# 47 TensorE instructions fewer ahead of the expert loop of a one-core decoder-layer step

## The chip, the core and the metric

The kernel runs on one core of one Trainium2 chip, as one program. Five engines take part, each with its own instruction stream: TensorE (PE in the profile; its weight loads are listed as PEld), VectorE (DVE), ScalarE (ACT), GpSimd (POOL) and SyncE (SP), which issues most of the DMAs. The engines order themselves by semaphores: an instruction that finishes adds to one, and a wait holds an engine's stream until a semaphore has reached a value. The metric is the device time of one execution in microseconds; lower is better.

## What is computed

One inference step of a decoder layer, in fp32, for a prompt of 256 tokens and 8 sequences of 4 new tokens (288 tokens in all, width 1024). Cut to what matters:

```
z      = rmsnorm(x) @ w_in                 # 7 column blocks of 512
ret_o  = chunked retention (4 heads)       # prompt chunks, and a recurrent state per sequence
moba_o = block-sparse attention (8 heads)  # 2048 cached keys per sequence, paged, top 3 of 8 blocks + own
h      = x + concat(ret_o gated, moba_o) @ w_out
y      = h + sum over top-4-of-32 experts: gate * (swiglu(tok @ w_gate_up + b) @ w_down + b)
out    = rmsnorm(y)                        # and the new keys, values and states
```

The weights of the 32 experts are 12.6 MB each, 402.7 MB together, and all of them are read, whatever the tokens choose.

## The kernel before

**Two stretches.** The TensorE program (the function under `block.tensor`) has a straight part and then a loop. The straight part, 5,630 instructions, does everything up to the router: the transposes of the inputs, the seven blocks of the input projection (`prompt_part(b, tile)` for the prompt's two token tiles, `sample_part(b)` for the new tokens), the scores of the cached keys (`k_unit`, woven into `prompt_part`), attention over the cached values in 16 sets (`value_set(n)`, two for each sequence), prompt attention, retention, the output projection, the router and the ranks. Then `with pe.Fori(0, PAIRS // 3)` runs five times over a body of three expert pairs (`pair`), and `last_pair` does the sixteenth pair in straight code again, followed by a branch over code for overfull experts and by `combine_last`.

**The expert weights.** A ring of nine 2 MB slots holds them (`RING = 9`). The SP queue issues one 2 MB load per slot (`load_turn`, `load_part`, line 2068): the first nine in the straight part, as the memory under each slot comes free, and every later one when `w_used` says that TensorE has finished with the slot. TensorE waits for `wt_in[slot]` ahead of the 16 matmuls (32 passes of the array) that read a slot: lines 985 (gate and up), 1016 (down), and 1036 and 1052 in the last pair.

**Waits on TensorE.** A ring of two PSUM banks passes results to ScalarE (`A`: `a_full`, `a_empty`) and another to VectorE (`V`: `d_full`, `d_empty`). Before a bank is written again, `ring.wait_empty(pe)` waits until its last contents were read. Since ScalarE and VectorE empty the banks in order, a wait for the n-th emptying covers every earlier one. The code also waits by name for single results, as `pe.wait_ge(a_empty, pt_done[g, half])` in `value_set`. In the program that runs, the first wait ahead of a matmul is carried by that matmul's weight load; further ones become wait instructions of their own (EVENT_SEMAPHORE), up to two waits in each. So a wait that goes takes an instruction with it only where it was not the one that the matmul carries, and not where it shared an instruction with a wait that stays.

**Warming.** `stay_awake(bank, times)` runs matmuls whose results nobody reads, 128x512 in fp32, each two passes of the array with a weight load for each: four instructions.

**Order at the start.** VectorE first empties the transposed gains (line 1435), then turns the page table into row numbers (line 1461), from which GpSimd gathers the cached keys; VectorE transposes each gathered unit (line 1481), and TensorE scores it. The transposed queries of the new tokens (line 1487) come from `sample_part(0)` (line 491).

Of the kernel before, what the change touches and what calls it, by code (L numbers as in the profile page):

```python
# [169 lines left out]
def build_kernel(nc, t, table, outs):  # L170

    with ExitStack() as ctx:
        def sem(name):
            return ctx.enter_context(nc.semaphore(name))

        ncols = table["late"][0]
        late_cols = sum(c for _, c in table.values()) - ncols
        WORDS = 53184
        arena = ctx.enter_context(nc.sbuf_tensor("arena", [P, WORDS], F32))
# [50 lines left out]
        def v_raw(n):  # L230
            home = KV + 4096 * (n % 3) if n % 3 < 2 else 12288 if n < 6 else 0
            return at(home, 8, 512)
# [33 lines left out]
        def pt_sb(g, half):  # L266

            return at(PT_AT[g][half], 8, P)
# [105 lines left out]
        win_in = [sem(f"win_in{i}") for i in range(3)]  # L374
# [7 lines left out]
        a_full, a_empty, d_full, d_empty = map(sem, ("a_full", "a_empty", "d_full", "d_empty"))  # L382
# [5 lines left out]
        soft_bias, probs_ready, own_probs = map(sem, ("soft_bias", "probs_ready", "own_probs"))  # L388
# [3 lines left out]
        mvs_ready, mk_stored, mv_stored = map(sem, ("mvs_ready", "mk_stored", "mv_stored"))  # L392
# [44 lines left out]
        def _(pe):  # L437
            A = Ring((0, 1), a_full, a_empty)
            V = Ring((2, 3), d_full, d_empty)
            mm, tr = nc.tensor.matmul, nc.tensor.transpose  # L440

            def transposes(ring, blocks, rows=P):

                ring.wait_empty(pe)
                b = ring.bank()
                col = 0
                for src in blocks:
                    m = src.shape[1]
                    last = tr(psum[0:m, b, col:col + rows], src, ident[0:rows, 0:rows])  # L449
                    col += rows  # L450
                return ring.filled(last)

            def evacuated(marks):
                for ring, n in marks:
                    pe.wait_ge(ring.empty, n)
# [4 lines left out]
            def stay_awake(bank, times):  # L460

                for _ in range(times):
                    mm(psum[:, bank, :].rearrange("p (a b) -> p a b", a=4), ident,
                       ident.unsqueeze(1).broadcast_to([P, 4, P]), start=True, stop=True)

            pe.wait_ge(consts_in, 16)
            stay_awake(5, 2)
            pe.wait_ge(gains_in, 64)
            V.wait_empty(pe)
            tr(psum[:, V.bank(), 0:20], gain_in[0:20, :], ident[0:20, 0:20])  # L470
# [12 lines left out]
            pe.wait_ge(d_empty, V.n)  # L483
            def sample_part(b):

                pe.wait_ge(win_in[b % 3], 16 * (b // 3 + 1))
                w = win[:, b % 3]
                A.wait_empty(pe)
                for k in range(KC):
                    for j in range(4):  # L490
                        last = mm(psum[NS * j:NS * (j + 1), A.bank(), 0:P],
                                  h_t[:, k, LP:TOK], w[:, k, j * P:(j + 1) * P],
                                  start=k == 0, stop=k == KC - 1)
                return A.filled(last)

            def k_unit(u):

                g, n = u // PAGES, u % PAGES
                bank = (4, 6)[u // 4 % 2]
                pe.wait_ge(k_trans, u + 1)  # L500
                if u == 0:
                    pe.wait_ge(qk_ready, 1)
                if u % 4 == 0 and u >= 8:
                    pe.wait_ge(s_evac, u // 4 - 1)
                kt = kt_sb[:, u % 2, :].rearrange("p (e t) -> p e t", e=16)
                for x in range(4):
                    for c in range(4):
                        last = mm(psum[NS * c:NS * (c + 1), bank, P * (n % 4):P * (n % 4 + 1)],  # L508
                                  qk[:, g, 4 * c + x, :], kt[:, 4 * c + x, :],
                                  start=x == 0, stop=x == 3)  # L510
                last.then_inc(k_scored, 1)

            def prompt_part(b, tile, amid=None):

                units = UNITS_IN[2 * b + tile]
                first = sum(UNITS_IN[0:2 * b + tile])
                pe.wait_ge(win_in[b % 3], 16 * (b // 3 + 1))
                w = win[:, b % 3]
                A.wait_empty(pe)
                bank = A.bank()  # L520
                for k in range(KC):
                    last = mm(psum[:, bank, :], h_t[:, k, tile * P:(tile + 1) * P],  # L522
                              w[:, k, :], start=k == 0, stop=k == KC - 1)
                    if k == KC - 1:
                        n = A.filled(last)
                    for u in range(first + units * k // KC, first + units * (k + 1) // KC):
                        k_unit(u)
                    if k == 3 and amid is not None:
                        value_set(amid)
                return n  # L530
# [6 lines left out]
            q_bank = A.bank()  # L537
            stay_awake(5, 2)
            mark["q_sample"] = (a_full, sample_part(0), q_bank)
            prompt_part(0, 0)  # L540
            mq = prompt_part(0, 1)
            mark["block0"] = (a_full, A.n)
            prompt_part(1, 0)
            prompt_part(1, 1)
            mk = sample_part(1)
            mark["block1"] = (a_full, A.n)
            mark["z1"] = [(a_empty, mk)]
# [8 lines left out]
            for g in range(2):  # L556
                for c in range(4):
                    last = mm(psum[NS * c:NS * (c + 1), 5, NS * g:NS * (g + 1)],
                              q_own[:, g, c, :], mk_t[:, c, LP:TOK], start=True, stop=True)
            last.then_inc(own_full, 1)  # L560
            mv = sample_part(2)
            mark["block2"] = (a_full, A.n)
            mark["z2"] = [(a_empty, mv)]
# [10 lines left out]

            def p_transposes(g, part):

                pe.wait_ge(probs_ready, g + 1)
                half, r0 = part // 2, 4 * (part % 2)
                n = transposes(A, [s_raw[:, g, 1024 * half + r:1024 * (half + 1):8] for r in range(r0, r0 + 4)])
                pt_done[g, half] = n  # L580

            pt_done, own_done, summed = {}, {}, {}
# [11 lines left out]
            def value_set(n):  # L594

                seq, half = n // 2, n % 2
                g, s = seq // 4, seq % 4
                bank = 6 + seq % 2
                if half == 0:
                    if seq < 2:  # L600
                        pe.wait_ge(s_evac, 8)
                    else:
                        pe.wait_ge(o_evac[seq % 2], seq // 2)
                    pe.wait_ge(d_empty, own_done[g])
                    pe.wait_ge(mvs_ready, 1)
                    mm(psum[0:NS, bank, :], pt_own[0:NS, g, s::4], mv_s[0:NS, :],
                       start=True, stop=False, skip_group_check=True)
                pe.wait_ge(a_empty, pt_done[g, half])
                pe.wait_ge(v_in[n % 3], 16 * (n // 3 + 1))
                pt = pt_sb(g, half)  # L610
                for r in range(8):
                    j = r % 4
                    last = mm(psum[NS * j:NS * (j + 1), bank, :], pt[:, r, s::4], v_raw(n)[:, r, :],  # L613
                              start=half == 0 and 0 < r < 4, stop=half == 1 and r >= 4, skip_group_check=True)
                last.then_inc(v_used, 1)
# [20 lines left out]
            n_rv = sample_part(5)  # L636
            mark["block5"] = (a_full, A.n)
            mark["z5"] = [(a_empty, n_rv)]
            p_transposes(0, 0)
            p_transposes(0, 1)  # L640
            own_transposes(0)
            for u in range(6):
                V.wait_empty(pe)
                heads = HEADS0[4 * u:4 * u + 4] if u < 2 else HEADS1[2 * (u - 2):2 * (u - 2) + 2]
                for n, h in enumerate(heads):
                    r = 64 * (h % 2)
                    tile, w = (0, P) if u < 2 else (1, LP)
# [4 lines left out]
            p_transposes(0, 2)  # L652
            p_transposes(0, 3)
            value_set(0)
            value_set(1)
            prompt_part(6, 0, 2)
            value_set(3)
# [9 lines left out]
            value_set(6)  # L667
            pe.wait_ge(a_empty, A.n)
            pe.wait_ge(d_empty, V.n)
            pe.wait_ge(a_empty, mv)  # L670
            for half, ring in ((0, A), (1, V)):
                ring.wait_empty(pe)
                b = ring.bank()
# [10 lines left out]
                                  pt_prompt[:, n1 + 1, :], start=False, stop=True)  # L684
                ring.filled(last)
            mark["prompt_o"] = [(A.full, A.n), (V.full, V.n)]
            prompt_mix = [(A, A.n), (V, V.n)]
            value_set(7)
            p_transposes(1, 0)
            p_transposes(1, 1)  # L690
# [3 lines left out]
            rt = []  # L694
# [10 lines left out]
            rt.append((V, transposes(V, [q_dec[0:NS, 1, c, :] for c in range(4)], NS)))  # L705
            mark["ret_t"] = [(A.full, A.n), (V.full, V.n)]
            value_set(9)
            evacuated(rt)

            sc = []  # L710
            for tile in range(3):
# [7 lines left out]
            mark["sc"] = (d_full, sc[2])  # L719

            pe.wait_ge(kdec_ready, 1)
            pe.wait_ge(a_empty, n_rv)
            for tile, ring in ((0, A), (1, V)):
                ring.wait_empty(pe)
                for h in range(RH):
# [70 lines left out]


            attention, retention = range(4, 8), range(4)
            evacuated(prompt_mix)
            pe.wait_ge(win_in[1], 16 * 3)  # L800
            sample_state(0)
            output_part(0, 0, 4, attention)
# [1374 lines left out]
```

## Time and profile before

| | us |
|---|---|
| median of 3 runs | 1259.18 (1256.39 to 1262.52) |
| the profiled execution, its own time | 1259.91 |
| its span, first to last instruction | 1258.1 |
| TensorE busy | 1210.4 (96%) |
| VectorE, ScalarE busy | 389.9, 233.9 |
| mean granted TensorE clock | 0.984 of full speed |
| bytes moved | 501.23 MB, 398 GB/s over the span |

A page of the profile gives busy time by engine, the span in 40 slices, the DMA queues, the chain of work that ended last (followed back from the last instruction, at each step to whatever released it), and the costliest groups of instructions. Matmuls are pipelined and their ends are modelled, so a busy TensorE need not be the limit. In the chain, "issue" is time in which the engine waited for nothing that the profile shows. In views of stretches, PEclk is the granted clock as a share of 2.4 GHz (0.50 is 1.2 GHz), and a DMA share of 1.00 means that all 16 DMA engines were busy throughout. Instructions reach an engine by DMA too: the profile lists these as a queue of the kind "instruction".

### The profile page before, as it was taken

The page shows a single profiled execution, that of the slowest core. Times are in us where ns is not written, and L with a number is a line of the kernel's source. Part 1 is how long each engine was busy: PE and PEld are TensorE (multiplying, and loading weights), DVE is VectorE, ACT ScalarE, POOL GpSimd, SP SyncE. Part 2 cuts the span into 40 slices and gives each one's busy share as a digit, 9 for nine tenths or more (in the row PEclk, how much of TensorE's full clock was granted, in tenths as well). Part 3 has the DMA queues.
Part 4 walks back from the last instruction along what each step waited for, and adds up shares of the span by engine and source line. Part 5 has one row for each costly group of instructions (what it writes and reads, how often), then busy time and mean ns, then how long its engine had stood idle before and what let it go on. Part 6 is the DMA issues. An engine that isn't in the chain of part 4 may idle for free.

```text
span 1258.1 us, 17284 instructions
## 1 busy us (share of the span) xinstructions
PE 1210.4 (96%) x7266; PEld 516.2 (41%) x7266; DVE 389.9 (31%) x559; ACT 233.9 (19%) x529; POOL 68.0 (5%) x69
## 2 busy tenths in 40 slices
PE   6999999999999999999999999999999999999997
PEld 3455444535543434343443434343443434343332
DVE  4999964454321111111221111111121111111112
ACT  3021153304111111010212112010112111110103
POOL 2222102230000000000000000000000000000000
PEclk8999999989899999999999999999999999999999
DMA  9999879989799999999999999999999999999993
GB/s 341 375 366 361 334 277 381 379 323 390 304 417 429 428 427 426 428 428 426 429 426 427 427 427 429 427 426 428 427 428 427 428 427 425 430 427 427 427 428 149
DMA packets 49870, 501.23 MB, mean 398 GB/s; under 512 B 5640, under 2 KB 6304, under 8 KB 18944
## 3 DMA queue, kind: packets, MB, share of 16 engines
q1 hardware_dynamic: 42272, 430.56, 82.0%
q0 software_dynamic: 7520, 69.47, 14.0%
q8 instruction: 68, 1.11, 0.4%
q14 instruction: 10, 0.08, 0.0%
HBM read 495.29 MB, written 4.72 MB: 397 GB/s over the span
## 4 chain that ended last, share of the span: by engine, by line
PE 70%; DMA 16%; DVE 8%; issue 5%; ACT 1%; SPq 0%; DVEq 0%; ACTq 0%; POOLq 0%
PE psum L985 27%; PE psum L1016 15%; DMA arena<-w_gate_up 12%; PE psum L895 6%; DVE arena L1481 6%; PE psum L913 3%; DMA arena<-w_down 3%; PE psum L522 2%; PE psum L901 2%; PE psum L925 2%; PE psum L613 2%; PE psum L738 2%; PE psum L932 1%; PE psum L449 1%; PE psum L1052 1%
## 5 line engine op out<-in xcount | busy, mean ns | idle before, releaser
L985 PE MATMUL psum<-arena 128*64 128x512 f32 x1920 | 423.4, 597 | 7.7 <-DMA arena<-w_gate_up 7.3
L985 PEld LDWEIGHTS psum<-arena 128*64 128x64 f32 x1920 | 136.4, 138 | 291.5 <-issue 273.8
L1818 DVE TENSOR_SCALAR arena<-psum 128x512 f32<-128x512 f32 x32 | 22.2, 692 | 683.4 <-PE psum L985 644.1
L1016 PE MATMUL psum<-arena 128*64 128x512 f32 x960 | 212.6, 595 | 0.0
L1136 ACT ACTIVATE arena<-psum 128x512 f32<-128x512 f32 (+3 forms) x188 | 95.5, 511 | 350.9 <-PE psum L1016 170.7
L1481 DVE STREAM_TRANSPOSE arena<-arena 128x2048 f32<-128x2048 f32 x32 | 121.2, 3939 | 3.4 <-PE psum L508 1.9
L1016 PEld LDWEIGHTS psum<-arena 128*64 128x64 f32 x960 | 66.2, 137 | 124.3 <-issue 122.5
L522 PE MATMUL psum<-arena 128*128 128x512 f32 x224 | 107.3, 616 | 0.5 <-ACT arena L1136 0.4
L1364 ACT ACTIVATE arena<-arena 128x512 f32<-128x512 f32 x30 | 18.9, 631 | 418.7 <-DVE arena L1818 418.7
L1136 ACT ACTIVATE arena<-psum,arena 128x128 f32<-128x128 f32 (+2 forms) x178 | 52.7, 395 | 189.9 <-PE psum L522 119.8
L895 PE MATMUL psum<-arena 128*128 128x128 f32 x512 | 78.7, 298 | 0.1
L895 PEld LDWEIGHTS psum<-arena 128*128 128x128 f32 x512 | 68.3, 204 | 16.4 <-issue 12.6
L913 PE MATMUL psum<-arena 128*128 128x512 f32 x128 | 63.6, 618 | 0.0
L522 PEld LDWEIGHTS psum<-arena 128*128 128x128 f32 x224 | 40.1, 192 | 46.9 <-issue 46.9
L1841 DVE TENSOR_TENSOR arena<-psum,arena 128x512 f32<-128x512 f32 (+1 forms) x80 | 48.0, 633 | 12.6 <-PE psum L913 12.6
L508 PE MATMUL psum<-arena 128*32 128x128 f32 x1024 | 35.4, 280 | 8.1 <-DVE arena L1500 5.2
L925 PE MATMUL psum<-arena 32*64 32x512 f32 x248 | 34.0, 617 | 8.8 <-issue 8.8
L508 PEld LDWEIGHTS psum<-arena 128*32 128x32 f32 x1024 | 26.7, 111 | 32.9 <-DVE arena L1481 17.1
L1954 POOL DMA_INDIRECT arena<-cache_k,arena x32 | 32.4, 1011 | 99.6 <-DVE arena L1481 91.0
L913 PEld LDWEIGHTS psum<-arena 128*128 128x128 f32 x128 | 21.7, 189 | 28.8 <-issue 23.6
L901 PE MATMUL psum<-arena 32*128 32x128 f32 x256 | 33.0, 335 | 0.0
L613 PE MATMUL psum<-arena 128*32 128x512 f32 x256 | 32.7, 633 | 0.0
(248 smaller groups left out, 717.6 us busy)
## 6 DMA issues: line engine op xcount, KB each, us to landing
arena<-w_gate_up SPq DMA_DIRECT2D x128, 2048.0 KB, 27.4
arena<-w_down SPq DMA_DIRECT2D x63, 2048.0 KB, 29.0
arena<-w_in SPq DMA_DIRECT2D x7, 2048.0 KB, 24.9
arena<-w_out SPq DMA_DIRECT2D x2, 2048.0 KB, 12.6
out<-arena SPq DMA_DIRECT2D x4, 512.0 KB, 3.9
out<-arena POOLq DMA_DIRECT2D x1, 2048.0 KB, 20.4
arena<-w_down SPq DMA_DIRECT2D x2, 1024.0 KB, 38.0
arena<-x_prompt SPq DMA_DIRECT2D x2, 512.0 KB, 5.3
```

The lines of the kernel that those rows point to most:

```text
L508: last = mm(psum[NS * c:NS * (c + 1), bank, P * (n % 4):P * (n % 4 + 1)], qk[:, g, 4 * c + x, :], kt[:, 4 * c + x, :], start=x == 0, stop= ...
L522: last = mm(psum[:, bank, :], h_t[:, k, tile * P:(tile + 1) * P], w[:, k, :], start=k == 0, stop=k == KC - 1)
L613: last = mm(psum[NS * j:NS * (j + 1), bank, :], pt[:, r, s::4], v_raw(n)[:, r, :], start=half == 0 and 0 < r < 4, stop=half == 1 and r >= ...
L895: mm(o, hn[:, tile, cols], sel[:, tile].rearrange("p a b -> p (a b)"), start=tile == 0, stop=False, skip_group_check=True)
L901: last = mm(o, hn[rows, 2, cols], sel[rows, 2].rearrange("p a b -> p (a b)"), start=False, stop=True, skip_group_check=True)
L913: last = mm(psum[:, 3 + half, :], sgt[:, P * tile:P * (tile + 1)], out2[:, 512 * half:512 * (half + 1)], start=True, stop=True)
L925: mm(psum[64 * g:64 * (g + 1), b, :], esel[E * b:E * (b + 1), e, :], bgu[E * b:E * (b + 1), g, :], start=True, stop=False, skip_group_chec ...
L985: last = mm(psum[64 * g:64 * (g + 1), b, :], xt[:, 2 * kk + m, lhs], gate_slot[slot][:, m, c:c + 512], start=False, stop=kk == 3 and m == ...
L1016: last = mm(psum[64 * g:64 * (g + 1), 2, :], at_sb[:, m, SLOTS * q:SLOTS * (q + 1)], down_slot[slot][:, m, 512 * g:512 * (g + 1)], start=q ...
L1136: return nc.scalar.activation(out, in_, ACT.Copy, scale=scale)
L1481: v.transpose(kt_sb[:, u % 2, :].rearrange("p (e b r) -> p r e b", e=16, b=32), k_raw[:, u % 4, :]).then_inc(k_trans, 1)
L1841: v.tensor_tensor(dst, got, dst, ALU.add).then_inc(comb_added, 1)
```

## The change

Waits on TensorE are taken out where another wait, earlier in its stream or beside it, already covers them; one warming matmul at the start is taken out. Nothing is changed on the other engines, in the loop or after it. All 47 instructions that go lie ahead of the loop, so its code, and all that follows, moves down by 47 instructions in TensorE's program.

```diff
             pe.wait_ge(consts_in, 16)
-            stay_awake(5, 2)
+            stay_awake(5, 1)
             pe.wait_ge(gains_in, 64)
...
             def sample_part(b):
-                pe.wait_ge(win_in[b % 3], 16 * (b // 3 + 1))
+                if b == 0:
+                    pe.wait_ge(win_in[0], 16)
...
             def prompt_part(b, tile, amid=None):
-                pe.wait_ge(win_in[b % 3], 16 * (b // 3 + 1))
+                if tile == 0 and b:
+                    pe.wait_ge(win_in[b % 3], 16 * (b // 3 + 1))
...
             def p_transposes(g, part):
-                pe.wait_ge(probs_ready, g + 1)
+                if part == 0:
+                    pe.wait_ge(probs_ready, g + 1)
...
             def value_set(n):
                 if half == 0:
-                    if seq < 2:
+                    if seq == 0:
                         pe.wait_ge(s_evac, 8)
-                    else:
+                        pe.wait_ge(mvs_ready, 1)
+                    elif seq >= 2:
                         pe.wait_ge(o_evac[seq % 2], seq // 2)
-                    pe.wait_ge(d_empty, own_done[g])
-                    pe.wait_ge(mvs_ready, 1)
+                    if s == 0:
+                        pe.wait_ge(d_empty, own_done[g])
                     mm(psum[0:NS, bank, :], pt_own[0:NS, g, s::4], mv_s[0:NS, :],
                        start=True, stop=False, skip_group_check=True)
-                pe.wait_ge(a_empty, pt_done[g, half])
+                if s == 0:
+                    pe.wait_ge(a_empty, pt_done[g, half])
                 pe.wait_ge(v_in[n % 3], 16 * (n // 3 + 1))
...
             pe.wait_ge(a_empty, A.n)
             pe.wait_ge(d_empty, V.n)
-            pe.wait_ge(a_empty, mv)
...
-            prompt_mix = [(A, A.n), (V, V.n)]
...
             value_set(9)
-            evacuated(rt)
+            evacuated(rt[-2:])
...
             pe.wait_ge(kdec_ready, 1)
-            pe.wait_ge(a_empty, n_rv)
...
-            evacuated(prompt_mix)
             pe.wait_ge(win_in[1], 16 * 3)
```

## Rows read from the trace of the kernel before

**Rows 1.** The page: span, and busy time of each engine.
```profile
span 1258.1 us, 17284 instructions
...
PE 1210.4 (96%) x7266; PEld 516.2 (41%) x7266; DVE 389.9 (31%) x559; ACT 233.9 (19%) x529; POOL 68.0 (5%) x69
```

**Rows 2.** Chain of waits from 940 us: start us, length us, what.
```profile
953.54 3.61 PE psum L985 x16
957.30 36.16 DMA arena<-w_gate_up
...
1194.74 36.52 DMA arena<-w_down
1231.30 3.65 PE psum L1052 x16
```

**Rows 3.** Stretches: us, busy (x count) PE, PEld, DVE, ACT, POOL; PEclk, DMA share, GB/s.
```profile
31.00:63.00 32.00, 31.92 (x319) 15.65 (x311) 32.00 (x9) 3.05 (x5) 8.02 (x8) 0.95 0.99 376
...
266.50:273.30 6.80, 6.80 (x20) 1.53 (x21) 0.69 (x1) 0.00 (x0) 2.70 (x2) 0.50 0.91 317
...
314.30:324.50 10.20, 9.65 (x44) 8.39 (x44) 6.44 (x26) 0.21 (x1) 0.00 (x0) 0.50 0.93 368
324.50:335.00 10.50, 10.20 (x61) 4.81 (x62) 2.98 (x8) 2.42 (x5) 0.00 (x0) 1.00 0.37 122
335.00:953.00 618.00, 611.15 (x3085) 242.30 (x3081) 109.75 (x187) 94.44 (x196) 0.00 (x0) 1.00 1.01 427
953.00:1240.00 287.00, 276.34 (x1357) 104.61 (x1351) 50.59 (x88) 41.54 (x83) 0.00 (x0) 0.99 0.99 420
```

**Rows 4.** TensorE, 160 to 200 us, chain of waits.
```profile
168.74 0.14 issue
...
171.72 0.04 issue
```

**Rows 5.** TensorE, 185 to 206 us, in order of time: start, length, line.
```profile
185.79 1.95 PE L613 MATMUL psum<-arena 128*32 128x512 f32 x16
187.67 3.70 PE L522 MATMUL psum<-arena 128*128 128x512 f32 x8
```

**Rows 6.** TensorE and its weight loads, 2 to 12 us, in order of time.
```profile
2.70 3.78 PE L463 MATMUL psum<-arena 128*128 128x512 f32 x4 [2.70 <-DMA arena<-shape_consts]
6.41 0.18 PEld L470 LDWEIGHTS psum<-arena 20*128 20x128 f32 x1 [1.50 <-DMA arena<-norm_g]
...
9.62 1.88 PE L463 MATMUL psum<-arena 128*128 128x512 f32 x4
```

**Rows 7.** TensorE and then VectorE, 19 to 30 us, in order of time.
```profile
19.11 2.71 PE L491 MATMUL psum<-arena 128*32 128x128 f32 x64
...
24.21 0.32 DVE L1487 STREAM_TRANSPOSE arena<-psum 128x128 f32<-128x128 f32 x1
```

**Rows 8.** One pass of the loop, as in rows 3.
```profile
497.60:667.50 169.90, 169.63 (x849) 66.87 (x849) 29.93 (x51) 24.55 (x52) 0.00 (x0) 0.99 1.01 428
```

**Rows 9.** Waits from 325 us: who waited for what: us in total, times, longest.
```profile
PE psum L925 <- issue: 8.8, 4, 2.4
```

**Rows 10.** Branches at the loop's end and after it: ns min/median/max, first and last start.
```profile
L1103 PEldq COMPARE_BRANCH  x5: 83/6189/6482, 491.4 to 1185.8; - x5
...
L1108 PEldq COMPARE_BRANCH  x1: 3560/3560/3560, 1242.0 to 1242.0; - x1
```

**Rows 11.** DMA queue of instructions, 0 to 327 us: packets, MB, share of 16 engines.
```profile
q8 instruction: 22, 0.36, 0.4%
```

**Rows 12.** The same, 492 to 664 us: one pass.
```profile
q8 instruction: 9, 0.15, 0.3%
```

**Rows 13.** The same, 492 to 494 us.
```profile
q8 instruction: 1, 0.02, 3.2%
```

**Rows 14.** The same, 495 to 497 us.
```profile
q8 instruction: 1, 0.02, 3.4%
```

**Rows 15.** The same, 1185 to 1189 us.
```profile
q8 instruction: 1, 0.02, 1.6%
```

## The prediction

> **What bounds the kernel now.** The page comes first: TensorE is busy for 96% of a span of 1258.1 us [rows 1], which looks like a kernel bound by TensorE. The stretches say otherwise for most of it. From 335 us on the DMA share is 1.01 at 427 GB/s, and it stays at 0.99 to the end of the loads [rows 3]: the 16 DMA engines are full for 900 us. TensorE is a little faster than they are. It draws down the nine slots filled ahead, and from 957 us on the chain of waits runs through the loads of expert weights, one stretch of 36 us after another, up to the last loads at 1231 us [rows 2]. So the end is set by three things: when the DMA engines become full, how long they need for the rest, and a tail of about 27 us after the load that TensorE takes up at 1231.30 us. When they become full is TensorE's doing: between 324.5 and 335 us the DMA share is only 0.37 [rows 3], because all slots are taken and the next load waits for the first slot that the loop gives back. An edit is thus worth what it takes off the path to the first slots of the loop, or off the DMA engines' work behind it. Time that TensorE gains within the loop it spends waiting for weights.
>
> **The wait instructions.** By the rule for waits (one rides on the matmul, the others go two by two), the instructions that go are: 14 in `sample_part` and `prompt_part` (6 and 8), 6 in `p_transposes`, 6 ahead of the first matmul of a sequence and 12 ahead of `pt` in `value_set`, 1 at `mv`, 3 at `evacuated(rt)`, none at `n_rv` (it shared an instruction) and 1 at `prompt_mix`: 43. The warming matmul makes four. That is the 47.
>
> What does one cost? It counts only where TensorE's array stands idle behind it. In the value sets it doesn't: the sixteen matmuls at 185.79 us end as the next eight start at 187.67, with no idle time shown between [rows 5], although wait instructions stand ahead of them; the sequencer issues them while the array works off its queue. Of the array's gaps between 150 us and the loop one has a removed instruction behind it, that of the second `p_transposes`: the bank is emptied at 168.74 us, and 0.14 us pass as "issue" before the transposes start, where a matmul that carries its own wait starts 0.04 us after its releaser [rows 4]. So 0.10 us on the path. The other 42 cost nothing. Ten lie before 149 us, where VectorE's transposes of the keys set the pace (32.00 of 32 us busy [rows 3]); 32 lie behind work in the array's queue. Without that cover each would cost the same 0.10 us, 4.3 us in all; that is the upper end of this term, its lower end is 0.
>
> **The warming matmul.** The first four passes start at 2.70 us and the last ends at 6.48, and the weight load for the first transpose of the gains starts at 6.41, released by the gains' DMA and not by the warming [rows 6]. Taking half of it out gives 0. Does it cost? That is rival C.
>
> **The loop's place.** This part has a term of its own. In the straight stretch TensorE issues 5,630 instructions while 22 packets of instructions of 16 KB arrive [rows 11]: 5630 / 22 = 256 for each, so code comes in blocks of 256. A pass of the loop is 849 weight loads, 849 matmuls [rows 8] and 48 others, 1,746 instructions, or six blocks and 210 instructions more. Yet a pass fetches 9 blocks [rows 12]: nothing stays from one pass to the next. The branch at the end takes 6.19 us (median), while one that is followed by a single fetch takes 3.56 us [rows 10]. During the loop's branch, issued at 491.4 us, two blocks come, one between 492 and 494 us and one between 495 and 497 [rows 13, 14]. In the last pass, where the branch at 1185.8 us isn't taken (83 ns), a block comes all the same [rows 10, 15]. So the first of the two is not the branch's target: it is the next block of the straight stream, called for because the branch lies shortly behind a block's beginning. The target is fetched only after it. How shortly? From need to use a fetch takes at most 3.56 us, in which TensorE gets through about 36 instructions (1,746 in 170 us). So the boundary lies 0 to 36 instructions ahead of the branch, and moved down by 47 the branch lies ahead of the boundary. Then the needless fetch goes from each of the four loop ends, and each branch should take about 3.6 us.
>
> On TensorE that removes most of 8.8 us of idle time in front of line 925, four times [rows 9]. Its worth at the end is nothing, since the DMA engines are full beside it [rows 3]. What counts is the fetch itself, as work of a DMA engine: 3.2% of 16 engines for 2 us are 1.02 us [rows 13]. Four fewer are 4.1 us of one engine's time. If loads were spread evenly around it, the end would move by 4.1 / 16 = 0.26 us. If all four had hit the engine that finishes last, by 4.1 us. I take 1.0, between the ends: a load counts as landed when its last engine is done, so a hold-up weighs more than a sixteenth, but successive fetches need not hit the same engine.
>
> The Trainium skill (Runtime: NRT & Kernel Launch, Instruction fetch mechanics) says that a taken branch whose target lies outside two blocks forces a fetch. By that rule every loop end pays one wherever the loop begins; this trace agrees as to the target's own fetch and shows a second that depends on the place. By the rule alone this term would be 0 instead of 1.0 us, which is rival A's time.
>
> **Sum.** -0.1 - 1.0 = -1.1 us: the profiled execution's 1259.91 us would become 1258.8. That execution lies 0.7 us above the median, so against the median the forecast is 1259.18 - 1.1 = **1258.1 us**.
>
> **Rivals.** *A, it doesn't do what it says about the loop.* If the sequencer reads ahead of what it issues, the boundary may lie just behind the branch now; moved, the loop would begin in the last instructions of a block, and each pass would fetch 9 blocks again. For it: I know the boundary only to some 36 instructions. Against: the fetch starts within 2.6 us of the branch. Then only 0.1 us is left: 1259.1 us.
>
> *B, TensorE is the limit of the loop after all.* Then the 8.8 us of idle time [rows 9] come off: 1259.18 - 0.1 - 8.8 = 1250.3 us. For it speaks the 96% of the page; against it a DMA share of 1.01 for 618 us and the chain through the loads after 957 us [rows 2, 3].
>
> *C, slower: the clock rises later at the start.* The same four passes take 3.78 us at 2.70 us, but 1.88 us at 9.62 us [rows 6]: the array starts at 1.2 GHz and soon has 2.4. With one warming matmul it may stay at 1.2 GHz longer. TensorE's place where this would count is `sample_part(0)`, which ends at 19.11 + 2.71 = 21.82 us, while VectorE takes it up at 24.21 [rows 7]: 2.4 us to spare. Two more warming groups and the transposes would have to run slow before it decides. The two groups at half clock cost 2 x (3.78 - 1.88) = 3.8 us, of which 1.4 are over the spare; with every later warming group and the transposes at half clock too it may be twice 3.8, or 5.2 over. VectorE then starts its chain of key transposes later by as much. I take 3.3, the middle: 1258.1 + 3.3 = 1261.4 us, slower than before. The Trainium skill (TensorE: Matmul & The Clock Gate, Why this matters for your kernels) advises to warm up with matmuls first, which speaks against taking one out; that the array starts at the lower clock, the trace shows, and what half the warming does no row shows.
>
> **How the numbers follow.** Forecast 0.72 (1258.1 us), A 0.13 (1259.1), B 0.04 (1250.3), C 0.11 (1261.4). One thing moves any of these cases. Two stretches of 6.8 and 10.2 us in front of the loop run at 1.2 GHz [rows 3], both on the path. The shorter, lost or found again in another execution, is worth up to half of it, 3.4 us. So the forecast's case reaches from 1258.1 - 3.4 = 1254.7 to 1258.1 + 3.4 = 1261.5. The fetches' upper end (4.1 instead of 1.0) gives 1255.0, the waits' (4.3 instead of 0.1) 1253.9; C's upper end gives 1263.3. I take 1253.9 to 1262.5, which leaves out B and the outer part of C, and with bad luck of the clock a little of the rest. A change within 0.5% (6.3 us) is about what a measurement can't tell from none. Below 1252.9 us lies B, and a little of the forecast's case with the clock's luck: 0.05. Above 1265.5 lies only C's upper end with bad luck: 0.03. Within: 0.92.
>
> **What would show it.** Right: 8 fetches in a pass instead of 9 and about 40 from 335 us on; loop branches of about 3.6 us; no idle time in front of line 925; TensorE's first waits for weights earlier than 953 us, by two pairs or so; DMA share still 1.01; the gap at 168.74 us down to 0.04. Wrong: branches of 6 us or more (A), or a DMA share under 1 in the loop (B), or `sample_part(0)` ending after 24.2 us (C). The prediction falls altogether if the loop takes its first slots back at another time than now for a reason that is in none of these, such as a wait whose cover arrives later than the wait did.

## The result: 6 us faster, just below the range

The changed kernel takes 1253.08 us (median of five, 1248.71 to 1253.93) against 1259.18 us before: a ratio of 0.9946 with a 95% interval of 0.9921 to 0.997, or 3.8 to 9.9 us less. Run once more beside the last experiments it took 1251.23 us, ratio 0.9935 [0.9919, 0.9952]. Medians and ratios here and below leave out two executions at a clearly lower granted clock, one of the kernel before (1283.03 us at 0.94) and one of the kernel with five more matmuls (1575.77 us at 0.75). The forecast was 1258.1 us with a range down to 1253.9; the sign was right, the size was not.

The page of the changed kernel's profiled execution (1253.93 us): span, busy time of TensorE and its neighbours, and the queue of instructions (packets, MB, share of 16 engines).

```profile
span 1252.1 us, 17237 instructions
...
PE 1209.7 (97%) x7264; PEld 516.7 (41%) x7264; DVE 390.3 (31%) x559; ACT 234.0 (19%) x529; POOL 68.0 (5%) x69
...
q8 instruction: 32, 0.52, 0.2%
```

TensorE's busy time is what it was [rows 1], so TensorE has no less to do. What has shrunk is the queue of instructions: 32 packets in the whole kernel, where before 22 came ahead of the loop and 9 in a single pass [rows 11, 12]. The same queue by stretches, 0 to 327, 322 to 492 (the first pass) and 664 to 1250 us:

```profile
q8 instruction: 22, 0.36, 0.4%
```
```profile
q8 instruction: 7, 0.11, 0.3%
```
```profile
q8 instruction: 4, 0.07, 0.0%
```

Between 492 and 664 us, and in each later pass until 1184 us, the view has no row for this queue at all: passes two to five fetch nothing. The branch at the loop's end (line 1103 before, 1104 now), ns min/median/max:

```profile
L1104 PEldq COMPARE_BRANCH  x5: 83/215/236, 492.1 to 1179.7; - x5
```

Its median was 6189 ns before [rows 10]. The waits of TensorE from 325 us on (who waited for what: us, times, longest):

```profile
PE psum L986 <- DMA arena<-w_gate_up: 11.7, 17, 1.2
PE psum L958 <- issue: 2.5, 1, 2.5
PE psum L1053 <- DMA arena<-w_down: 0.9, 2, 0.5
PE psum L1037 <- DMA arena<-w_gate_up: 0.4, 1, 0.4
```

The 8.8 us that stood in front of line 925 [rows 9] are gone from the list. The chain of waits (start us, us, what), and the stretches as in rows 3, show who limits the loop:

```profile
837.30 35.50 DMA arena<-w_gate_up
895.14 36.39 DMA arena<-w_gate_up
...
1188.65 36.51 DMA arena<-w_down
1225.20 3.65 PE psum L1053 x16
```
```profile
335.00:837.00 502.00, 502.00 (x2541) 199.29 (x2539) 89.80 (x153) 78.93 (x162) 0.00 (x0) 1.00 1.01 427
837.00:1235.00 398.00, 384.97 (x1905) 147.13 (x1903) 70.56 (x122) 57.05 (x116) 0.00 (x0) 1.00 1.00 425
```

As before the DMA engines are full throughout, and the chain goes into the loads at 837 us instead of 957 [rows 2]. The chain's last w_down is taken up at 1225.20 us, 6.1 us earlier than before.

So the gain can be placed. The first load into a slot that the loop gives back is issued at 333.25 us (332.56 before): 0.7 us later. The two lines, before and changed:

```profile
332.56 0.35 SPq L2068 DMA_DIRECT2D arena<-w_gate_up  x1
```
```profile
333.25 0.35 SPq L2069 DMA_DIRECT2D arena<-w_gate_up  x1
```

From there to the landing of the last w_down in the chain (1188.65 + 36.51 = 1225.16; before 1194.74 + 36.52 = 1231.26) it is 891.9 us instead of 898.7: 6.8 less. From there to the end of the span it is 26.9 us instead of 26.8. The sum, 0.7 - 6.8 + 0.1 = -6.0 us, is the difference of the two profiled executions (1259.91 and 1253.93). Everything gained is gained in the loop, which the edit doesn't touch. The 891.9 and 898.7 are called the loop's time below.

### The profile page after: what moved, and what is told of

The parts are those of the page before. It is cut to its first block, busy times and chain, and to the rows that moved or that the text cites. A ratio compares the mean times of both kernels' runs of the same rounds, so it can differ in the third digit from the quotient of the medians.

```text
span 1252.1 us, 17237 instructions
## 1 busy us (share of the span) xinstructions
PE 1209.7 (97%) x7264; PEld 516.7 (41%) x7264; DVE 390.3 (31%) x559; ACT 234.0 (19%) x529; POOL 68.0 (5%) x69
## 2 busy tenths in 40 slices
DMA packets 49834, 500.64 MB, mean 400 GB/s; under 512 B 5640, under 2 KB 6304, under 8 KB 18944
## 4 chain that ended last, share of the span: by engine, by line
PE 66%; DMA 21%; DVE 8%; issue 4%; ACT 1%; SPq 0%; DVEq 0%; ACTq 0%
PE psum L986 23%; DMA arena<-w_gate_up 17%; PE psum L1017 13%; PE psum L896 6%; DVE arena L1482 5%; DMA arena<-w_down 3%; PE psum L524 3%; PE psum L914 3%; PE psum L902 2%; PE psum L926 2%; PE psum L618 2%; PE psum L740 2%; PE psum L449 1%; PE psum L933 1%; PE psum L1053 1%
```

## Experiments

Three theories. *P*, the loop's place: at its new address it touches one block of 256 instructions fewer, TensorE keeps it from pass to pass, and the DMA engines are rid of 36 fetches. *W*: the removed waits and the warming are the gain. *B*, the prediction's rival: TensorE limits the loop and no longer stands idle at its ends.

The pads of the first two kernels, and of a later one, are instructions that add to a semaphore nobody waits for, spread over the first ten calls of `prompt_part`:

```
             units = UNITS_IN[2 * b + tile]
+            if b < 5:
+                for _ in range(PADS[2 * b + tile]):
+                    pe.sem_inc(pad, 1)
```

**The new waits at the old address.** The changed kernel with 47 pads.

> The waits and the warming of the changed kernel, the loop's address of the kernel before: 47 semaphore instructions that nobody waits for stand on TensorE in the first ten prompt_part calls, where TensorE waits for VectorE anyway. Theory P (the loop's place decides: at the old address it spans eight blocks of 256 and every pass fetches it again): 68 fetches of instructions on the page, loop branches of about 6.2 us, TensorE's first wait for weights in the chain at about 957 us again, and 1259.2 us, up to 1260.3 because the clock at the start still rises late. Theory W (the removed waits and the warming are themselves the gain): 1253 us as after, whatever the fetches do. Theory B (the gain is TensorE's idle time at the loop's ends): 1259 us too, so this run doesn't tell P from B.

1260.52 us, ratio 1.0012 [1.0, 1.0025]: the whole gain is gone, though every removed wait is still out. The queue of instructions, the branch and the chain's last load:

```profile
q8 instruction: 68, 1.11, 0.4%
```
```profile
L1108 PEldq COMPARE_BRANCH  x5: 83/6134/6314, 492.9 to 1187.7; - x5
```
```profile
1196.66 36.56 DMA arena<-w_down
1233.26 3.65 PE psum L1057 x16
```

The first load is issued at 334.01 us, so the loop takes 1233.22 - 334.01 = 899.2 us, as before the change. This is against W.

**The old waits at the new place in a block.** The kernel before with 209 pads: 209 + 47 = 256.

> The waits and the warming of the kernel before, all of them, with 209 more semaphore instructions ahead of the loop, so that the loop begins at the same place within a block of 256 as in the changed kernel (209 + 47 = 256), one block further on. Theory P: 32 or 33 fetches, loop branches of about 0.22 us, and 1252 to 1253.5 us (the clock at the start rises early as before, which may be worth up to 1 us against the changed kernel). Theory W: 1259 us or more, because every wait is still there and 209 instructions were added. A third possibility, that it is the exact address and not the place within a block: 1259 us with 68 fetches.

1284.22 us, ratio 1.0185 [1.0162, 1.0209], slower than any theory said. The loop itself did what P says:

```profile
q8 instruction: 33, 0.54, 0.2%
```
```profile
L1107 PEldq COMPARE_BRANCH  x5: 83/215/237, 522.3 to 1209.7; - x5
```
```profile
1218.67 36.51 DMA arena<-w_down
```

Its first load is issued at 363.50 us, and 1255.18 - 363.50 = 891.7 us. The time was lost ahead of it: the first load goes out 30.9 us later than before the change, and 26.3 of these stand in TensorE's waits:

```profile
PE psum L526 <- issue: 26.3, 10, 2.9
```

Some 21 pads in a row at the head of each call are not hidden: 26.3 / 209 = 0.126 us for each, on average. The granted clock is lower there as well: 0.89, 0.90 and 0.89 in the stretches 63 to 94, 94 to 126 and 126 to 157 us, where the kernel before has 1.00. So the time of this run says nothing of W; its loop says that the old waits don't keep the gain away. It also shows that a semaphore instruction on TensorE that nothing covers costs little more than the 0.10 us that the prediction read from the gap at 168.74 us.

**Each half of the edit alone.** The changed kernel with 24 of the wait instructions put back (those of `p_transposes` and of `value_set`, as in the diff's removed lines), and the kernel before with only the other 23 taken out (one warming matmul, `sample_part`, `prompt_part`, `mv`, `rt`, `n_rv`, `prompt_mix`). In both the loop begins at the same address, 24 instructions behind the changed kernel's.

> The changed kernel with 24 of its 43 wait instructions put back: the 6 of p_transposes (with the one wait that was exposed, at 168.74 us), and the 18 of value_set. The loop begins 24 instructions further on than in the changed kernel. Theory P (every place from 0 to 46 instructions into a block lets the loop touch only seven blocks): 32 fetches and 1253.2 us, 0.1 more than the changed kernel. Theory W: 24/43 of 6.1 us comes back, 1256.5 us. If the loop must begin at the very first instructions of a block: 68 fetches and 1259 us.

> The other half of the edit alone, on the kernel before: one warming matmul, the 14 waits of sample_part and prompt_part, and those at mv, rt, n_rv and prompt_mix go (23 instructions); the 24 of p_transposes and value_set stay. The loop begins at the same address as in the run with the 24 put back. Theory P (the place alone): 32 fetches, branches of about 0.22 us, 891 to 892 us from the loop's first load (333 us) to the last w_down taken up, as in the changed kernel, and 1252.5 us. Theory W (each removed wait is worth its part): what the run with 24 put back didn't lose must be here, so at most 1256 us and not less than 1253; if each half alone gives the whole 6 to 7 us, W is out, since the two halves would add up to twice what both together give.

1251.79 us, 0.9944 [0.9927, 0.9961], and 1251.56 us, 0.9939 [0.9923, 0.9956]. Both pages have 32 packets of instructions, and both branches read 83/215/236. The loop takes 891.6 and 892.3 us. Each half gives the whole gain; W is out. The one exposed wait shows in the kernel that has it back, as the prediction had it. The two groups of `p_transposes` stand 1.39 us apart with the wait:

```profile
168.78 0.71 PE L449 MATMUL psum<-arena 128*128 128x128 f32 x4
170.17 0.68 PE L449 MATMUL psum<-arena 128*128 128x128 f32 x4 [0.68 <-ACT arena L1134]
```

In the changed kernel they stand 1.30 us apart:

```profile
168.66 0.71 PE L449 MATMUL psum<-arena 128*128 128x128 f32 x4
169.96 0.71 PE L449 MATMUL psum<-arena 128*128 128x128 f32 x4 [0.58 <-ACT arena L1137]
```

**The edge.** The changed kernel with 33 pads, between 24 (kept) and 47 (not kept).

> The changed kernel with 33 of the semaphore instructions that nobody waits for, in the first ten prompt_part calls: the loop begins 9 instructions behind the place at which it still stayed (24) and 14 ahead of the one at which it no longer did (47). The edge worked out from the traces (seven blocks hold 1,792 instructions, a pass has 1,746, and the changed loop begins 4 to 21 instructions into a block) lies between 25 and 42. 32 fetches and about 1253 us if the edge lies above 33; 68 fetches and about 1260 us if it lies below. Anything between the two, such as 50 fetches, would speak against a store that keeps all or nothing of the loop.

1252.76 us in a single run, and neither 32 nor 68 fetches. The page, the stretch from 829 to 1000 us, and the branch:

```profile
q8 instruction: 41, 0.67, 0.2%
```
```profile
q8 instruction: 9, 0.15, 0.4%
```
```profile
L1108 PEldq COMPARE_BRANCH  x5: 83/228/6193, 491.5 to 1180.1; - x5
```

Nine more than 32, and all nine in the fourth pass; the queue has no row from 492 to 664 us, nor from 1000 to 1172. One of the four taken branches takes 6.2 us, the median one 0.23. So it isn't all or nothing for the loop, as I had put it, but for each pass. That fits a read-ahead that at this place gets past the boundary in some passes and not in others: where it calls for one block more, the whole next pass is fetched again, and otherwise nothing; more than that it fits, one execution doesn't show. The loop takes 893.0 us, 1.2 more than the mean of the kernels that kept it (891.8, below): 0.13 us for each of the 9, where those kernels differ by 0.8 us among themselves.

**The warming matmul put back.** The changed kernel with `stay_awake(5, 2)` ahead of the gains.

> The changed kernel with its second warming matmul put back (4 instructions; the loop begins 4 further on). Theory P with rival C's mechanism (one warming matmul lets the clock rise at 12.2 us instead of 7.1, which delays the stages ahead of the loop by about 1.1 us): 32 fetches, clock up at about 7 us, the second sample_part line starting at about 19.1 us again instead of 21.9, p_transposes about 1.1 us earlier, and 1252.0 us. If the delay is given back by the stretches at half clock ahead of the loop, which also shift: 1253.1 us, as the changed kernel.

1252.67 us, 0.9948 [0.993, 0.9966], with 32 fetches. TensorE at the start, in the changed kernel:

```profile
2.76 2.07 PE L463 MATMUL psum<-arena 128*128 128x512 f32 x2 [2.76 <-DMA arena<-shape_consts]
...
6.29 3.78 PE L463 MATMUL psum<-arena 128*128 128x512 f32 x4
9.86 1.92 PE L449 MATMUL psum<-arena 128*128 128x128 f32 x8
...
21.90 2.16 PE L492 MATMUL psum<-arena 128*32 128x128 f32 x64
```

With the second warming matmul:

```profile
2.71 3.78 PE L463 MATMUL psum<-arena 128*128 128x512 f32 x4 [2.71 <-DMA arena<-shape_consts]
...
6.84 2.43 PE L463 MATMUL psum<-arena 128*128 128x512 f32 x4
9.12 1.04 PE L449 MATMUL psum<-arena 128*128 128x128 f32 x8
...
19.12 3.06 PE L492 MATMUL psum<-arena 128*32 128x128 f32 x64
```

The mechanism of rival C is there: with one warming matmul the next four passes take the 3.78 us of the lower clock level, 1.2 GHz (later ones 1.88), and the first transposes of x 1.92 us (later groups of the same size 1.04; in the kernel with 47 pads, with one warming matmul as well, the first take 1.22). The level is read from these durations. The view of stretches reads a granted clock of 1.00 from 0 to 12 us in both kernels, but the trace's records of the clock begin, at 1.00, only at 12.15 us in the changed kernel and at 7.79 us with two warming matmuls. The key transposes on VectorE (line 1482) begin at 21.28 us instead of 20.48, and line 449 at 168.66 instead of 167.76. VectorE in the changed kernel, and with the second warming matmul:

```profile
21.08 0.17 DVE L1472 RECIPROCAL arena<-arena 128x2 f32<-128x2 f32 x1 [5.30 <-ACT arena L1177]
21.28 3.97 DVE L1482 STREAM_TRANSPOSE arena<-arena 128x2048 f32<-128x2048 f32 x1
```
```profile
19.22 0.17 DVE L1472 RECIPROCAL arena<-arena 128x2 f32<-128x2 f32 x1 [5.31 <-ACT arena L1177]
20.48 3.90 DVE L1482 STREAM_TRANSPOSE arena<-arena 128x2048 f32<-128x2048 f32 x1 [1.09 <-DMA arena<-cache_k,arena]
```

In the first kernel they wait for ScalarE's work on x, in the second for the gathered keys. But the first load of the loop goes out at 332.36 us here, at 332.56 before the change, at 333.25 and 333.56 in two executions of the changed kernel, and at 332.01 and 332.10 in the two half edits, which have one warming matmul as well. So something else moves the loop's start as much as the warming does. It may be the clock ahead of the loop (a granted clock of 0.54 from 315 to 326 us in the changed kernel, 0.69 with the 24 waits put back); no run tests it. At the end no difference can be measured: 1252.67 us against 1253.08 and 1251.23.

**TensorE's time in the loop.** The changed kernel with more matmuls at the end of each pass, five, then three:

```
                 for third in range(3):
                     pair(i * 3 + third, in_turn(i, third), True)
+                stay_awake(5, 5)
```

> The changed kernel with five matmuls of the warming kind at the end of each pass of the loop (20 instructions, ten passes of the array at about 0.21 us, 2.1 us of TensorE for each of 5 passes, 10.7 us in all, more than the 8.8 us that TensorE stood idle at the loop's ends before); the loop keeps to seven blocks. Nothing is added for the DMA engines. Theory P with the fetches' work on the DMA engines as the cause: 1253 us, the same as the changed kernel within 0.5 us, with TensorE's first wait for weights in the chain later than 837 us. Theory B (the loop gained because TensorE no longer stands idle at its ends): 1262 to 1264 us.

> As the run with five more matmuls in each pass, but with three (12 instructions). That run's trace shows 0.45 us for a pass of the array (ten take 4.49 us between 495.06 and 499.55 us), not the 0.21 us taken for it, so it added 22 us to TensorE and cost about 4. Three matmuls are six passes of the array: 2.7 us in each pass of the loop, 13.5 us in all, more than the 8.8 us of the loop's ends in the kernel before and about what TensorE waits for weights in the changed kernel (11.7 + 0.4 + 0.9 us). Theory P with the DMA engines as the limit: no change against the changed kernel run beside it (within 1 us), waits for weights in the loop near 0, 32 fetches. Theory B (TensorE limits the loop): 13 us more. If TensorE's time counts in part, as 4 us of 22 do: 2.4 us more.

With five: 1255.84 us, 0.9973 [0.9963, 0.9983]. I had the size wrong by a factor of two, as the timeline shows:

```profile
495.06 4.56 PE L463 MATMUL psum<-arena 128*128 128x512 f32 x10
499.55 1.09 PE L926 MATMUL psum<-arena 32*64 32x512 f32 x8
```

That is 4.49 us for a pass, 22.4 us for five, and it cost 3 to 5 us (1253.08 and 1251.23 without). No wait for weights is left in the list of this run: TensorE had used up all it had to spare and had become the limit. The loads land as before: 32 fetches, and the loop takes 1223.91 - 331.94 = 892.0 us. With three matmuls, in the timeline and the waits:

```profile
496.11 2.84 PE L463 MATMUL psum<-arena 128*128 128x512 f32 x6
498.88 1.09 PE L926 MATMUL psum<-arena 32*64 32x512 f32 x8
```
```profile
PE psum L986 <- DMA arena<-w_gate_up: 3.1, 4, 1.2
```

2.77 us a pass, 13.9 us in all, and 1251.95 us, 0.9941 [0.9927, 0.9955], beside 1251.23 us for the changed kernel in the same comparison. TensorE lost 13.9 us in the loop, more than the 8.8 us that stood at its ends before, and the end didn't move; most of the time came out of waiting for weights (3.1 us instead of 11.6 in the changed kernel beside it). With 32 fetches the loop takes 1224.47 - 332.99 = 891.5 us. B is out.

**As many bytes, spread.** The changed kernel with 36 copies of 16 KB in the queue of the loads:

```
                     load_part(i * 6 + part // PARTS, part % PARTS, part % RING)
+                    if u % 4 == 0:
+                        sp.dma_start(outs[0][0][bass.ds(i * TURN + u, 4), :],
+                                     t["x_prompt"][0][0:4, :]).then_inc(extra_in, 16)
```

> The changed kernel with 36 copies of 16 KB from memory to memory added to the queue of the weight loads, one after every fourth load of the loop: as many bytes as the 36 fetches that went, and nothing for TensorE. (The copies land in the first output, which the last store writes over.) Theory P, if what counts is a DMA engine's time and each copy falls on few engines: about 7 us more, 1260 us. If the copies are spread over all 16 engines: 0.59 MB in and out at 427 GB/s, 1.4 to 2.8 us more, 1254.5 to 1256 us, and the difference to 7 us is what the concentration on one engine costs. Theory B: no change from these copies beyond that, since TensorE isn't touched.

1254.21 us, 0.9956 [0.994, 0.9973], beside 1251.56 us for the half edit in the same comparison, with intervals that overlap. The page:

```profile
DMA packets 50986, 501.23 MB, mean 401 GB/s; under 512 B 6216, under 2 KB 7456, under 8 KB 20096
```

In the changed kernel it counts 49834 packets, 5640 of them under 512 B and 6304 under 2 KB. A copy is thus 32 packets, 16 of them under 512 B and 16 larger ones: the 16 KB go out in 16 parts. The loop takes 1225.60 - 332.89 = 892.7 us, 0.9 more than the kernels that keep the loop, which differ by 0.8 among themselves. So 36 times 16 KB in small parts cost at most about 1 us in the loop, where 36 fetches cost 7. What a fetch costs is not its bytes. The trace's records of the 16 parts in which a weight load lands say where it is: the time from the first to the last part, for the 34th and the 190th load.

```
kernel                           34th    190th load
before                           2.62    10.43 us
changed, 47 pads                 2.84    10.64
changed, 33 pads                 2.91     4.37
changed                          3.04     3.02
changed, 24 waits put back       2.98     3.00
changed, 36 copies               2.83     2.91
```

Up to the 34th load, in the first pass, all fetch alike and all spread alike. After that the parts drift apart by 7.8 us where all four later passes fetch, by 1.5 where one does, and not at all where none does or where the copies come instead. A load is there when its last part is.

The sixteen parts one by one show how. In the kernel before, a fetch starts at 543.7 us, between the landing of the 51st load (from 540.7 us) and of the 52nd (from 545.6 us). The parts in order of landing, us after the load's first part:

```
load
 51   0.00 0.21 0.25 0.28 0.42 0.56 1.15 1.29  1.62 1.68 1.93 2.18 2.29 2.74 2.76  4.16
 52   0.00 0.20 0.26 0.28 0.40 0.56 1.15 1.28  1.68 1.92 2.18 2.29 2.74 2.76 3.16  4.15
190   0.00 0.31 0.34 0.35 0.37 0.76 1.23 2.02  8.11 8.49 8.59 9.06 9.07 9.45 9.48 10.43
```

One part has moved, from 1.62 to 3.16, and fifteen are where they were. Fetch after fetch it goes on like that: from the 34th to the 190th load the sixteen times add up to 62.5 us more, over 39 fetches, so 1.6 us for each; it is 1.5 in the kernel with 47 pads (60.1 us, 39 fetches) and 1.5 in the one with 33 (17.9 us, 12 fetches). At the 190th load eight parts are still within 2.0 us of the first, and the other eight are 8.1 to 10.4 us behind. The last part moves in the loads that land at the 4th, 12th, 20th, 28th and 36th fetch of passes two to five, so at every eighth. So a fetch puts one part of the loads back by about 1.5 us, and the fetches go in turn over the same eight. For the last part, the one that counts, that is 1.5 / 8 = 0.19 us for each fetch, close to the price found at the end (0.20, below). That a part stands for one of the 16 DMA engines is taken from their number: the records don't name the engine.

## Why the prediction was wrong

The kernels that differ in the loop's place; the loop's time runs from the first load into a freed slot to the landing of the w_down that the chain ends with. The place is counted from the changed kernel's.

| kernel | place | fetches | loop, us | median, us | ratio |
|---|---|---|---|---|---|
| before | +47 | 68 | 898.7 | 1259.18 | 1 |
| changed, 47 pads | +47 | 68 | 899.2 | 1260.52 | 1.0012 |
| changed, 33 pads | +33 | 41 | 893.0 | 1252.76 | one run |
| changed, 24 waits put back | +24 | 32 | 891.6 | 1251.79 | 0.9944 |
| other half alone | +24 | 32 | 892.3 | 1251.56 | 0.9939 |
| changed, two warming | +4 | 32 | 891.5 | 1252.67 | 0.9948 |
| changed | 0 | 32 | 891.9, 891.8 | 1253.08, 1251.23 | 0.9946, 0.9935 |
| before, 209 pads | 0, a block on | 33 | 891.7 | 1284.22 | 1.0185 |

**The step that failed** is the count of fetches in the term for the loop's place: 8 in a pass instead of 9, four fewer in all, worth 1.0 us. The prediction read from [rows 12] that nothing stays from one pass to the next, and carried that over to the changed kernel, where it no longer holds. Four fewer were forecast, 36 fewer came, and they brought 7.1 us in the loop (898.95 - 891.8, below). The rows held the hint: the loop is six blocks and 210 instructions, 9 blocks came in a pass, and the block that falls away is the ninth. Where the loop touches one block too many, a pass fetches not one block anew but all nine; where there is room, it fetches none. What the runs show is that seven blocks and the one read ahead stay (the changed kernel, +4, +24), that eight and the one read ahead don't (+47), and that at +33 one of the four passes was fetched again. By this count TensorE has room for eight blocks, or 2,048 instructions.

The Trainium skill (Runtime: NRT & Kernel Launch, Instruction fetch mechanics) gives TensorE's instruction memory as 128 KiB, or 2048 instructions, a FIFO that is filled in blocks of 256; the runs agree, with packets of 16 KB for 256 instructions each, eight blocks that stay (32 fetches) and nine that are all fetched again (68). Of that section the prediction weighed only the rule on taken branches, which does not hold here: a branch back over seven blocks took 0.215 us and fetched nothing.

**The price of a fetch** was nearly right: 0.25 us taken (1.0 for four), and (898.95 - 891.8) / 36 = 0.20 us measured, 898.95 being the mean of the two kernels at +47 and 891.8 that of the five at 0 to +24 without further pads (0.13 from the nine fetches at +33). In part that was luck. The 1.0 was a choice between 0.26 and 4.1 that no row decided, and a fetch was taken as 1.02 us of an engine's time, where the parts of the loads go back by about 1.5, in turn over eight. With 36 fetches at its own price the prediction would have said 1259.18 - 0.1 - 9 = 1250.1 us.

**Branches of about 3.6 us** were forecast and 0.215 us came, for the same reason. The boundary argument behind it was right: the block called for ahead of the target was the next one of the straight stream, and moved down by 47 the branch lies ahead of it.

**TensorE's time in the loop at nothing** was right: the idle time in front of line 925 went, and 13.9 us put in its place changed nothing at the end. Rival B's 1250.3 us lies near the second measurement by accident; its mechanism is not at work. That the DMA engines stay the limit was right as well (share 1.01, chain through the loads, earlier by two pairs: 837 instead of 957 us).

**The waits at 0.1 us** were right. The gap at 168.74 us before is 0.04 us now, between 169.91 and 169.96 us in the chain, and neither half of the edit's waits shows in a time.

**The warming matmul at nothing** was half right. The clock does rise later, but the delay didn't come through `sample_part(0)`, which ends at 24.06 us and so, as the prediction put it, before 24.2. It came through the transposes of x and the work behind them, which VectorE waits for ahead of its first key transposes. It is 0.8 us at 21 us and 0.9 at 169 us against the run with two warming matmuls, and can't be measured at the end.

**The range** took the fetches' upper end from the price alone (4.1 us for four fetches) and none from the count. Rival A asked whether the count would stay at nine; that it might go to zero stood nowhere.

No version came out ahead of the changed kernel: the two half edits and the one with two warming matmuls are within its intervals.

## What to carry to other kernels

Count the instructions of a long loop and where it begins within a block: if it fits together with the read-ahead, passes after the first fetch nothing, and any edit ahead of it can push it over that edge or back, whatever the edit was for. Where a resource shows "everything is fetched again each time", ask what happens one unit below, before pricing the change unit by unit. And where an edit moves code, run it once with idle instructions that restore the old address before the gain is put down to the edit.

## What the runs showed of the hardware

A fetch of 16 KB costs about 0.2 us at the end of a loop that is limited by DMA, while a copy of 16 KB that goes out in 16 parts costs at most 0.9 / 36 = 0.03 us. Each fetch puts one of the 16 parts of the loads back by about 1.5 us, in turn over the same eight. The branch of a kept loop takes 0.215 to 0.237 us, of one that is fetched again 5.9 to 6.5. At the edge a loop was kept in some passes and not in others of one execution. Semaphore instructions in a row on TensorE, 21 at a time, cost 0.126 us each on average.
